# Whole fp32 weights in a mixed feed-forward order, conditioning on TensorE, and a token-row tail in an eight-core decoder layer

## The edit

The feed-forward weights are no longer split: the linear branch, the convolved branch and the down-projection all multiply plain fp32 weights. The stationary operand of many matmuls is now 64 columns wide and goes to one half of the array or the other (`halves`). The stream order of the feed-forward part is one linear, one gated and one down tile per step. The ring has 12 slots, and 4 more (`LATE`) that open late, where tensors of attention have been. Conditioning sections 0 and 1 are formed by TensorE with `cond` as the stationary operand; VectorE takes GpSimd's scaling of `hT`. Queries are issued in pairs with four buffers. The output projection puts features on partitions. The last part works on token rows: 128 partitions hold 64 tokens times two halves of the features. The transposed probabilities of batch 1 are copied by ScalarE (even heads) and VectorE (odd heads).

```diff
-RING = 10
-DOWN_RING = 8
-DOWN_AHEAD = 8
-DOWN_EARLY = 3
+RING = 12
+UP_BANKS = 3
...
-    order += [("up", f) for f in range(FT)]
-    order += [("down", i) for i in range(FT // 2)]
+    for j in range(FT // 2):
+        order += [("linear", j), ("gated", j)]
+        if j >= LAG:
+            order.append(("down", j - LAG))
+    order += [("down", j) for j in range(FT // 2 - LAG, FT // 2)]
     return order
 
 
 STREAM = stream_order()
-LAST_ADA = ("ada", 1, KT // 2 - 1)
+FIRST = 2
+LAST_ADA = ("ada", FIRST - 1, KT // 2 - 1)
+LAST_DOWN = ("down", FT // 2 - 1)
 PLACE = {name: i for i, name in enumerate(STREAM)}
+
+
+LATE = 4
+LATE_OPEN = {PLACE["wo", 0]: 0, PLACE["wo", 1]: 1, PLACE["wo", 1] + 9: 2, PLACE["wo", 1] + 10: 3}
...
-                if i >= RING:
-
-                    for used, value in after_use(STREAM[i - RING]):
+                if BEFORE[i] is not None:
+
+                    for used, value in after_use(STREAM[BEFORE[i]]):
                         sp.wait_ge(used, value)
+                if i in LATE_OPEN and LATE_OPEN[i] == 0:
+                    sp.wait_ge(wide_full, row_unit(KT - 1) + 1)
+                if i in LATE_OPEN and LATE_OPEN[i] == 2:
+                    sp.wait_ge(proj_full, proj_unit("probs", BATCHES - 1, BH - 1) + 1)
...
-            pool.wait_ge(rstd_done, 1)
-            for k in range(KT):
-                nc.gpsimd.tensor_tensor(hT[:, k], hT[:, k], rstd, ALU.mult).then_inc(scaled, 1)
-
-
-            for f in range(FT):
-                if pool_splits(f):
-                    pool.wait_ge(down_hi_done, f + 1)
-                    nc.gpsimd.tensor_tensor(down_lo[:, f % DOWN_RING], strips(("down", f // 2))[:, f % 2],
-                                            down_hi[:, f % DOWN_RING].bitcast(F32), ALU.subtract
-                                            ).then_inc(down_lo_done[1], 1)
...
+            def weigh_ada(s, i):
+
+                name = ("ada", s, i)
+                pairs = [(half, a) for half in range(2) for a in range(2)]
+                if name == LAST_ADA:
+                    pe.wait_ge(ada_in_half, 16)
+                    pairs.sort(key=lambda pair: pair[1])
+                else:
+                    arrived(pe, name)
+                for n, (half, a) in enumerate(pairs):
+                    if name == LAST_ADA and n == 2:
+                        arrived(pe, name)
+                    last = nc.tensor.matmul(ada_bank[s][half][E * a:E * a + 1, :], cond[:, 2 * i + a:2 * i + a + 1],
+                                            strips(name)[:, a, T * half:T * (half + 1)], start=i == 0, stop=i == KT // 2 - 1)
+                    if i == KT // 2 - 1 and a == 1:
+                        last.then_inc(ada_full, 1)
+                    elif n == 3:
+                        last.then_inc(ada_used, 1)
...
             def first_half(b):
                 query(b, 0)
-                if b == 0:
-                    pe.wait_ge(ident_got, 16)
-                else:
+                query(b, 1)
+                if b > 0:
                     turn_probs(b - 1, range(BP))
-                query(b, 1)
+                query(b, 2)
+                query(b, 3)
                 if b > 0:
                     turn_probs(b - 1, range(BP, BH))
                 pe.wait_ge(head_read, (head_unit(b - 1, BH - 1) if b > 0 else ada_unit(1)) + 1)
                 if b > 0:
                     pe.wait_ge(window_read, 2 * BP * b)
-                for n in range(2 * BP):
-                    if 0 < n and n % BP < BP - 1:
-                        query(b, n + 1)
-                    fold_keys(b, n)
-                    if n % BP == BP - 1:
-                        query(b, n + 1)
-                        dilated_scores(b, 1 + n // BP, 0)
-                        dilated_scores(b, 1 + n // BP, 1)
+                for g in (1, 2):
+                    for p in range(BP):
+                        fold_keys(b, BP * (g - 1) + p)
+                        if g == 2 and p == 1:
+                            query(b, 6)
+                            query(b, 7)
+                    query(b, 4 * g)
+                    query(b, 4 * g + 1)
+                    dilated_scores(b, g, 0)
+                    dilated_scores(b, g, 1)
...
+            def project(p):
+                name = ("wo", p // 2)
+                pe.wait_ge(o_read, p + 1)
+                if p % 2 == 0:
+                    arrived(pe, name)
+                for o in range(KT):
+                    bank, cols = wo_bank[o // (KT // 2)], slice(NQ * (o % (KT // 2)), NQ * (o % (KT // 2) + 1))
+                    for at in halves if p >= PAIRS // 2 else (slice(0, P),):
+                        last = nc.tensor.matmul(bank[at, cols], strips(name)[:, p % 2, P * o + at.start:P * o + at.stop], oT[:, p],
+                                                start=p == 0 and o % (KT // 2) == 0,
+                                                stop=p == PAIRS - 1 and o % (KT // 2) == KT // 2 - 1)
+                    if p == PAIRS - 1 and o % (KT // 2) == KT // 2 - 1:
+                        last.then_inc(wo_full, 1)
+                    elif o == KT - 1:
+                        last.then_inc(wo_used, 1)
...
+            for p in range(PAIRS):
+                project(p)
+            pe.wait_ge(o_read, PAIRS)
             sum_squares(0)
             sum_squares(1).then_inc(sum2_full, 1)
-            sum_ada(SECTIONS - 1)
-
-
-
-            def up_conv(f):
-                name = ("up", f)
+            spread_ada(SECTIONS - 1)
+            for half, at in enumerate(halves):
+                last = nc.tensor.matmul(final_bank[at, :], ones[0:1, 0:E], last_rows[0:1, 1, T * half:T * (half + 1)],
+                                        start=True, stop=True)
+            last.then_inc(final_full, 1)
+            for o in range(KT):
+                last = nc.tensor.matmul(x1_bank[halves[o // (KT // 2)], P * (o % (KT // 2)):P * (o % (KT // 2) + 1)],
+                                        x1[:, o, HALO:NQ], ident[:], start=True, stop=True)
+            last.then_inc(x1_turned, 1)
...
+            def linear(j):
+
+                name, cols = ("linear", j), 2 * P
                 arrived(pe, name)
-                if f >= 2:
-                    pe.wait_ge(a_read, f - 1)
+                if j == 0:
+                    pe.wait_ge(h2_step, 7)
...
+                for k in range(KT // 2):
+                    for half, at in enumerate(halves):
+                        last = nc.tensor.matmul(linear_bank[at, 0:cols], h2[:, KT // 2 * half + k, HALO:NQ],
+                                                strips(name)[:, half, cols * k:cols * (k + 1)], start=k == 0, stop=k == KT // 2 - 1)
+                last.then_inc(linear_full, 1)
...
+                        last = nc.tensor.matmul(bank[at, 0:NQ], strips(name)[:, f % 2, P * k + at.start:P * k + at.stop],
+                                                h2[:, k], start=k == 0, stop=k == KT - 1)
+                last.then_inc(gated_full, 1)
...
             def down(f):
-                pe.wait_ge(acted, f + 1)
-                tile = act_parts[:, f].rearrange("p a n -> p (a n)")
-                for part, done in ((down_hi, (down_hi_done, f + 1)), (down_lo, low_of_down(f))):
-                    pe.wait_ge(*done)
-                    for half in range(2):
-                        last = nc.tensor.matmul(y_half[half][:], tile, part[:, f % DOWN_RING, T * half:T * (half + 1)],
-                                                start=f == 0 and part is down_hi, stop=f == FT - 1 and part is down_lo)
-                last.then_inc(down_used, 1)
-
-            up_conv(0)
-            up_conv(1)
-            up_linear(0)
+                name = ("down", f // 2)
+                if name == LAST_DOWN and f % 2 == 0:
+                    pe.wait_ge(down_in_half, 16)
+                elif name == LAST_DOWN or f % 2 == 0:
+                    arrived(pe, name)
+                pe.wait_ge(mixed_done, f + 1)
+                for half, at in enumerate(halves):
+                    last = nc.tensor.matmul(y_bank[at, :], mixed[:, f], strips(name)[:, f % 2, T * half:T * (half + 1)],
+                                            start=f == 0, stop=f == FT - 1)
+                last.then_inc(down_used if f < FT - 1 else y_full, 1)
+
             for j in range(FT // 2):
-                more = j + 1 < FT // 2
-                if more:
-                    up_conv(2 * j + 2)
-                turn_up(2 * j)
-                if more:
-                    up_conv(2 * j + 3)
-                else:
-                    for f in range(DOWN_EARLY):
-                        down(f)
-                turn_up(2 * j + 1)
-                if more:
-                    up_linear(j + 1)
-            for f in range(DOWN_EARLY, FT):
+                linear(j)
+                gated(2 * j)
+                gated(2 * j + 1)
+                turn_linear(j)
+                if j >= LAG:
+                    down(2 * (j - LAG))
```

(154 more changed lines are left out.)

485 lines of the change are left out of this document (232 added, 253 removed).

## The computation

```python
mod = silu(c) @ w_ada + b_ada                       # (1024) @ (1024, 6144)
sh1, sc1, g1, sh2, sc2, g2 = split(mod, 6)
h = rms_norm(x, norm_mix) * (1 + sc1) + sh1
y = dilated_mixture_attention(h, w_in, w_out)       # q, k, v of three groups; windows 128/1, 512/4, 2048/16
x = x + g1 * y
h = rms_norm(x, norm_ffn) * (1 + sc2) + sh2
a, u = split(h @ w_up, 2)                           # w_up (1024, 5632)
a = causal_depthwise_conv(a, conv_w, width=3) + conv_b
x = x + g2 * ((silu(a) * u) @ w_down)               # w_down (2816, 1024)
out = rms_norm(x, norm_final)
```

## The kernel as it stood

| what | value |
|---|---|
| time, median of 3 | 418.43 us |
| the profiled execution: its time, its span on the slowest core | 416.57 us, 414.8 us |
| busy: TensorE, VectorE, ScalarE, GpSimd | 84%, 53%, 35%, 11% of the span |
| moved by DMA | 105.17 MB, mean 254 GB/s |
| chain that ended last | PE 68%, DVE 18%, DMA 7%, ACT 3%, issue 3% |

### Its profile

The page is one execution under the profiler, slowest core; times in us unless marked ns, Lnnn a source line. Parts: engine busy times, 40 slices in busy tenths (PEclk is TensorE's granted clock), DMA queues, the critical chain, the costliest instruction groups (busy, mean ns, idle before and its releaser), DMA issues.

```text
span 414.8 us, 8029 instructions; the slowest of 8 cores (412.0 to 414.8 us)
## 1 busy us (share of the span) xinstructions
PE 349.8 (84%) x3394; PEld 310.4 (75%) x3394; DVE 221.9 (53%) x392; ACT 144.2 (35%) x332; POOL 46.9 (11%) x24
## 2 busy tenths in 40 slices
PE   0503399999998999999999989988899999969593
PEld 0203389999887999998889979952599999957372
DVE  0599622121666435215655633473426778888974
ACT  1500042221434413003334133313327666757812
POOL 0059000000000000000000000000000000568800
PEclk9955579999999999989999988989889999998977
DMA  7999999975289999933796296089989999984000
GB/s 182 333 343 325 341 339 345 333 235 196 103 262 314 354 329 314 310 149 103 242 325 247 80 317 242 9 296 326 332 323 326 334 344 344 344 292 185 0 2 25
DMA packets 15083, 105.17 MB, mean 254 GB/s; under 512 B 1668, under 2 KB 1992, under 8 KB 2504
## 3 DMA queue, kind: packets, MB, share of 16 engines
q1 hardware_dynamic: 14904, 104.58, 74.6%
q10 hardware_dynamic: 144, 0.09, 0.1%
HBM read 104.40 MB, written 0.26 MB: 252 GB/s over the span
## 4 chain that ended last, share of the span: by engine, by line
PE 68%; DVE 18%; DMA 7%; ACT 3%; issue 3%; SPq 0%; DVEq 0%; ACTq 0%
PE bank L491 11%; PE bank L462 8%; PE bank L680 8%; PE bank L474 7%; PE bank L589 7%; DVE acc L967 7%; PE bank L449 7%; DMA ring<-in_ada 4%; PE bank L692 4%; DMA ring<-in_up 3%; PE bank L436 3%; DVE down_lo L1115 3%; PE bank L713 2%; PE bank L613 2%; DVE act_parts L1176 2%
## 5 line engine op out<-in xcount | busy, mean ns | idle before, releaser
L405 POOL TENSOR_TENSOR down_lo<-ring,down_hi 128x1024 fp32r<-128x1024 f32 x11 | 29.4, 2683 | 321.8 <-ACT down_hi L879 321.8
L967 DVE SCALAR_TENSOR_TENSOR acc<-ring,cond,acc 128x1024 f32<-128x1024 f32 x42 | 59.7, 1422 | 2.1 <-DMA ring<-in_ada 0.5
L491 PE MATMUL bank<-hT,ring 128*128 128x196 f32 x256 | 46.8, 336 | 0.0
L1006 DVE COPY fold<-bank 128x272 f32<-128x272 f32 (+1 forms) x40 | 19.8, 498 | 46.2 <-PE bank L462 37.1
L491 PEld LDWEIGHTS bank<-hT,ring 128*128 128x128 f32 x256 | 43.8, 194 | 0.0
L680 PE MATMUL bank<-ring,h 128*68 128x128 f32 x352 | 43.2, 278 | 0.0
L680 PEld LDWEIGHTS bank<-ring,h 128*68 128x68 f32 x352 | 40.0, 144 | 0.0
L436 PE MATMUL bank<-ones,acc 128*128 128x1 f32 x96 | 17.2, 311 | 25.8 <-DVE acc L967 14.7
L436 PEld LDWEIGHTS bank<-ones,acc 128*128 128x128 f32 x96 | 17.4, 278 | 26.9 <-DVE acc L967 15.5
L589 PE MATMUL bank<-p_t,rows 128*128 128x136 f32 x256 | 32.4, 289 | 1.3 <-ACT rows L794 0.7
L462 PE MATMUL bank<-q_diag,ring 128*128 128x136 f32 x256 | 33.3, 286 | 0.0
(11 more groups left out here) (118 smaller groups left out, 466.8 us busy)
## 6 DMA issues: line engine op xcount, KB each, us to landing
ring<-in_ada SPq DMA_DIRECT2D x23, 1024.0 KB, 13.5
ring<-in_up SPq DMA_DIRECT2D x22, 1024.0 KB, 8.3
ring<-in_q SPq DMA_DIRECT2D x12, 1024.0 KB, 15.7
ring<-in_k SPq DMA_DIRECT2D x12, 1024.0 KB, 13.8
ring<-in_v SPq DMA_DIRECT2D x12, 1024.0 KB, 9.9
ring<-in_down SPq DMA_DIRECT2D x11, 1024.0 KB, 8.0
ring<-in_wo SPq DMA_DIRECT2D x4, 1024.0 KB, 13.3
hT<-in_slots SPq DMA_DIRECT2D x2, 1024.0 KB, 10.6
```

What stands on the lines that cost most here:

```text
L405: nc.gpsimd.tensor_tensor(down_lo[:, f % DOWN_RING], strips(("down", f // 2))[:, f % 2], down_hi[:, f % DOWN_RING].bitcast(F32), ALU.subtr ...
L491: last = nc.tensor.matmul(bank, strips(name)[:, p % 2, P * k:P * (k + 1)], hC[:, k, :, J_W:JK], start=k == 0, stop=k == KT - 1)
L967: nc.vector.scalar_tensor_tensor(dst, src, scale, dst, ALU.mult, ALU.add).then_inc(acc_done, 1)
```

## Measured

The kernel now needs 15.1% less time.

The changed kernel took 354.3 and 356.9 us, against 418.4 us for the kernel before: ratio 0.849 (95% interval 0.844 to 0.855).

A forecast was written before the change was run, and what follows sets the result against it. It took TensorE to bound attention and the weight stream the feed-forward part: 414.8 less 21 (start and attention), 5 (ring), 26 (end) and 1.5 (tail) gives a span of about 361, time 2 to 3.6 above, so 364 us, range 350 to 380.

The forecast's parts named there:

- The stream stays the limit, 9.4 us a step: Feed-forward: the weight stream sets the pace; a step of three tiles moves 3.15 MB, 9.4 us at 333 GB/s.
- stand still until 274.35 us: Before feed-forward: the old kernel's stream stood still before the transfer issued at 274.35 us; it should restart near 253 us.
- TensorE's part is 6 to 8 us a step: Feed-forward: half-width matmuls at 39 ns a record of 68 columns put TensorE's work at 6 to 8 us a step.
- Start: about 9 us earlier: Start: with two conditioning sections moved from VectorE to TensorE, the first query comes about 9 us earlier.
- Attention: some 2 us of granted clock and 6 us of smaller things: Attention: busy TensorE saves some 2 us of clock; query pairs, shared probability copies and moved conditioning strips perhaps 6 us.
- the earlier restart of the stream: Before feed-forward: the stream restarts near 253 us, 18 to 21 us sooner, with two or more tiles ahead.
- 26 us at the end: End of feed-forward: with splitting gone, only the last down tile remains after the stream, about 1.5 us; 26 us saved.
- 5 us for the ring: Feed-forward: the larger ring takes 5 us off the span.
- The tail: Last part of the kernel: the last 10 us shrink to about 8.5, 1.5 us saved.
- The way to slower: Feed-forward: TensorE busy only two thirds, clock falls, fp32 matmuls take 12 to 16 us a step; 425 us; slower 0.04.

The follow-up runs named there:

- The changed kernel on the 434 us chip: The changed kernel run once more, unaltered, on another chip: 370.3 us, a single run, against 433.6 us for the kernel before, ratio 0.854.

## Review

### Why the prediction was right, and where it failed

The forecast was 364 us, within 350 to 380. The kernel took 354.3 and 356.9 us, 7 to 10 below the likeliest value. The direction and the size were right; the account of the feed-forward part was not, and that the time came so near is in part luck, because terms missed in both directions.

**The main cause.** Of 62.3 us less span, 42.2 come from the feed-forward part, which shrank from 103.6 to 61.4 us. TensorE set its pace before for the first 49 us, and the splitting of the weights for most of the rest; now TensorE sets it throughout, with less work. Two things did it. The splits went: with whole weights alone, put into the kernel before, the part took 88.8 us and the kernel 412.0 instead of 429.2 us. And the convolved branch changed sides: weights are now the stationary operand in 64-column halves, and 68 columns of tokens stream. With the old form of this branch put back alone, the part took 87.0 instead of 61.4 us, and the kernel's ratio to the kernel before rose from 0.85 to between 0.90 and 0.91. The two terms, 14.8 and 25.6 us, make 40.4 of the 42.2. They were measured from opposite ends, one added to the old kernel and one taken from the new, and on different chips, so the sum is a check and not a proof. On a chip that granted less clock the new part took 70.0 us (granted 0.88); if the old form stayed at 87.0 us there, the second term would be 17 us, an estimate.

The form is cheaper because of what streams. The old one streams 8 times 128 columns a block, the new one 8 times 68 in each half. Measured, a block went from 1.82 to 0.95 us (half of 3.64 and of 1.89). That is 1.78 ns a column before, and 1.74 ns after if the two halves stream at once; one behind the other it would be 0.87 ns. So the halves ran at once, and 1.9 times fewer columns took 1.9 times less. The Trainium skill, "TensorEngine Tiling (Array Packing)", gives 2x column tiling for a stationary side of 64 columns under "When to Use Tiling", and says under "Key Properties" that different tiles can load weights and multiply in parallel. The trace agrees: the price of a column comes out the same only if they do.

**"The stream stays the limit, 9.4 us a step": this step failed.** The step was 5.57 us, with TensorE busy 61.38 of 61.39 us and the DMA share at 0.83. The forecast had read the saturated stream of the kernel before (DMA share 0.95) as the limit, while TensorE was nearly as full in the same window (70.89 of 75.80 us). Removing the splits from the kernel before left its up-projection step at 6.11 us, all of it TensorE. The rate of the stream was right (316 GB/s over the part with the old ring, 333 to 359 in the windows from 300 to 330 us of the changed kernel), but the stock was missed. At the first feed-forward matmul the changed kernel had 18.2 MB left to move, the kernel before 26.0 (79.2 of 105.2 MB moved), and the stream ended at about 340 us where 349 was forecast. The deeper ring is what makes the forecast's limit go away: with 10 slots and none of the four that open late the stream set the end of the part, which took 80.5 us, and the kernel took 372.5 us on a chip where the kernel before took 429.2 (ratio 0.867). Even so the ring was worth only 6 to 8 us of the kernel's time.

The forecast also had the stream of the kernel before stand still until 274.35 us. It moved at most 5 GB/s from 258 to 267 us, but 422 GB/s from 270 to 272.

**"TensorE's part is 6 to 8 us a step"** was a little high (5.57). It was worked out from 39 ns a record, the average over a row whose first 64 records ran at a granted clock of 0.50 (71 ns each); within the new step a record takes 30 ns.

**"Start: about 9 us earlier".** The first query came 10.3 us earlier (52.6 to 42.3). With the old start put back it came 7.1 us later on core 0 (49.3 against 42.2), so about 7 of the 10 us are the first two conditioning sections on TensorE; what gave the other 3 was not tried. That kernel took 380.6 us on the 429.2 us chip, which puts the new start at 3 to 4 per cent of the kernel before.

**Attention: some 2 us of granted clock and 6 us of smaller things.** From first query to first feed-forward matmul core 3 needed 229.2 us (43.4 to 272.6) instead of 248.6, 19.4 less, with a granted clock of 0.98 instead of 0.95. Core 6, the slowest, needed 242.5, only 6.1 less, because of one drop of its clock, told below. So the term was far too small on seven cores and a little too large on the one that counts. No run took the changes in attention apart, so which of them gave how much stays open. The sum did not fit its own terms either: 9, 2 and 6 make 17 us, while 21 were taken off, the figure for the earlier restart of the stream. Measured were 16.4 on the slowest core.

**"26 us at the end".** The sum took 5 us for the ring and 26 for the splits, 31 in all, for a part that shrank by 42.2. Taking the splits out by itself gave 14.8, so that term was too large, and the convolved branch, worth 25.6, appeared in no term, because a part held up by the stream would not have felt it. **The tail** went from 10.0 to 6.3 us, where 8.5 was forecast.

**The way to slower** (TensorE idle a third of the time, so that its clock falls) did not come: TensorE is not idle there, and the granted clock was 1.00.

### What to carry to other kernels

When two resources are both nearly full in a stretch, their busy shares don't say which one sets the pace; the chain of waits does, and so does a run that takes work from one of them. For few tokens, count the columns that stream: here weights stationary in half-width blocks, with 68 columns of tokens streaming, beat weights streaming by 128. Other widths were not tried. A deeper ring pays once compute falls below the stream: what matters is how many bytes are left when the stretch begins.

### What the hardware showed beside this

One drop of the clock cost a core 9 us. On core 6 TensorE stood still for 2.79 us in the middle of the values of attention, put down to no wait that the profile shows. The output projection right after it took 19.72 us; on core 3, without such a pause, it took 10.78. From the chains of core 6, then core 3:

```profile
252.40 2.79 issue
...
257.81 19.72 PE bank L735 x176
```

```profile
255.09 10.78 PE bank L735 x176
```

Core 6 in narrow windows:

```profile
255.00:258.00 3.00, 2.81 (x56) 2.68 (x56) 0.15 (x2) 0.00 (x0) 0.00 (x0) 0.69 1.02 358
258.00:261.00 3.00, 3.00 (x16) 3.00 (x16) 0.15 (x2) 0.00 (x0) 0.00 (x0) 0.50 1.00 350
...
273.00:276.00 3.00, 3.00 (x58) 3.00 (x58) 0.00 (x0) 0.00 (x0) 0.00 (x0) 0.50 0.81 328
276.00:279.00 3.00, 1.97 (x56) 1.83 (x52) 1.38 (x4) 0.15 (x1) 0.00 (x0) 0.90 0.56 194
```

It kept the lower level of 1.2 GHz (0.50) for about 18 us with TensorE busy in every one of them. Cores 2 and 4 had pauses of 2.13 and 2.24 us at the same place and lost no clock, and a pause of 3.00 us on core 2 at 217.25 us was followed by 9 us at 1.00 (219 to 228 us). So the length of a pause alone does not tell whether the clock falls. What the pause itself is stays open; that it causes the drop is argued from the order of the two, not tried.

On another chip the dense feed-forward part ran slower by clock. The changed kernel on the 434 us chip, core 0:

```profile
304.00:306.00 2.00, 2.00 (x22) 1.61 (x20) 0.00 (x0) 0.00 (x0) 0.00 (x0) 0.81 0.94 344
...
312.00:314.00 2.00, 2.00 (x64) 1.96 (x62) 0.45 (x2) 0.40 (x1) 0.00 (x0) 1.00 1.03 336
```

Its part took 70.0 us on core 3 (granted 0.88) instead of 61.4. Here 0.81 stood in five neighbouring windows of 2 us, and in every half microsecond within them, with TensorE busy all the time, and matmuls of 256 columns lasted 435 to 438 ns where they last 379 at 1.00. So this is a level between 0.50 and 1.00 and not a mixture of the two. The Trainium skill, "TensorE: Matmul & The Clock Gate", section "Seeing it yourself", describes it as a third state beside the other two, 13/16 of full speed (81.2 %), taken by a whole die. The trace agrees on this chip: the median matmul of 256 columns took 435 to 437 ns on all eight cores. It does not on the first one, where that median was 379 ns on all eight cores, at 1.00, with the same kernel; the measurement decides, and what differs between the chips stays open. The older form of the convolved branch kept 1.00 for all of its 87 us on core 0 of its chip, but cores 4 to 7 were granted 0.91 to 0.92 over that part. The changed kernel was not run there, so whether the denser form loses more to the clock stays open.
